# Sample tokens' expert values gathered row by row, beside a dense value sweep over the prompt tokens alone

**Profile.** How to read it: one execution, slowest core, us unless ns; L and a number is a source line. 1 busy time by engine, 2 the same in 40 slices (tenths; PEclk the granted TensorE clock), 3 DMA queues, 4 the chain that set the end, 5 groups by cost and what they waited for, 6 DMA issues and landing times. The chain is left out here.

```text
span 4893.3 us, 114306 instructions
## 1 busy us (share of the span) xinstructions
PE 4684.4 (96%) x49481; PEld 3652.4 (75%) x49481; DVE 3220.1 (66%) x6336; ACT 2204.5 (45%) x3067; POOL 739.8 (15%) x354
## 2 busy tenths in 40 slices
PE   7999999999989999999996799999999899999998
PEld 4677789995537777899964477779997577778997
DVE  3695778546365967686455487777744487677844
ACT  3575343443215763434442277333343377434343
POOL 0362000004003630000010066000001156000000
PEclk8999999999989999999996699999999899999999
DMA  3444444445374444444441344444444344444443
GB/s 115 125 160 159 147 151 145 156 159 173 110 283 122 156 160 147 152 147 153 160 137 46 96 154 161 152 150 148 148 160 136 109 143 160 155 147 152 144 160 126
DMA packets 286871, 717.26 MB, mean 147 GB/s; under 512 B 25795, under 2 KB 103444, under 8 KB 285348
## 3 DMA queue, kind: packets, MB, share of 16 engines
q1 hardware_dynamic: 286374, 709.95, 43.6%
HBM read 679.19 MB, written 30.67 MB: 145 GB/s over the span
## 5 line engine op out<-in xcount | busy, mean ns | idle before, releaser
L1722 DVE SCALAR_TENSOR_TENSOR b_lo<-raw,b_hi 128x1024 f16<-128x1024 f32 x800 | 980.2, 1225 | 895.0 <-ACT b_hi L1531 889.6
L1531 ACT ACTIVATE b_hi<-raw 128x1024 f16<-128x1024 f32 x800 | 842.9, 1054 | 1028.4 <-PE ps L1644 1028.4
L1623 PE MATMUL ps<-x_hi,b_hi 128*128 128x320 f16 x4608 | 1273.2, 300 | 23.4 <-DVE x_lo L254 23.0
L1624 PE MATMUL ps<-x_lo,b_hi 128*128 128x320 f16 x4608 | 1273.7, 300 | 0.0
L1641 PE MATMUL ps<-w_hi,b_lo 128*128 128x256 f16 x4096 | 1118.2, 273 | 0.0
L1641 PE MATMUL ps<-w_lo,b_hi 128*128 128x256 f16 x4096 | 1118.0, 273 | 0.0
L1641 PE MATMUL ps<-w_hi,b_hi 128*128 128x256 f16 x4096 | 1117.7, 273 | 0.0
L1644 PE MATMUL ps<-w_lo,b_hi 128*128 128x64 f16 x4096 | 789.3, 193 | 0.0
L1644 PE MATMUL ps<-w_hi,b_lo 128*128 128x64 f16 x4096 | 789.3, 193 | 0.0
L1644 PE MATMUL ps<-w_hi,b_hi 128*128 128x64 f16 x4096 | 789.0, 193 | 0.0
L1611 POOL TENSOR_TENSOR b_lo<-raw,b_hi 128x1024 f16<-128x1024 f32 x288 | 617.1, 2143 | 829.2 <-ACT b_hi L1529 829.2
(11 more groups left out here) (282 smaller groups left out, 6925.4 us busy)
## 6 DMA issues: line engine op xcount, KB each, us to landing
raw<-in_peer_uT SPq DMA_DIRECT2D x512, 512.0 KB, 3.3
raw<-in_peer_v SPq DMA_DIRECT2D x512, 512.0 KB, 3.3
raw<-in_peer_w_q SPq DMA_DIRECT2D x64, 512.0 KB, 4.0
w_in<-in_ret_w_in SPq DMA_DIRECT2D x48, 512.0 KB, 5.0
w_in<-in_sgu_w_in SPq DMA_DIRECT2D x32, 512.0 KB, 7.6
s_in<-in_state_ret SPq DMA_DIRECT2D x32, 512.0 KB, 5.6
out<-s_new SPq DMA_DIRECT2D x32, 512.0 KB, 3.9
w_in<-in_gla_w_in SPq DMA_DIRECT2D x24, 512.0 KB, 4.7
```

The costliest lines, as they stand in the source:

```text
L1531: nc.scalar.activation(b_hi[:, p], raw[:, p], ACT.Copy, scale=scale_of(n)).then_inc(s.hi, 1)
L1623: nc.tensor.matmul(dst, b_hi[:, p, k, :], x_hi[:, k, :], start=(k == 0), stop=False)
L1624: nc.tensor.matmul(dst, b_hi[:, p, k, :], x_lo[:, k, :], start=False, stop=False)
L1722: nc.vector.scalar_tensor_tensor(out=b_lo[:, p].rearrange("p k e -> p (k e)"), in0=raw[:, p].rearrange("p k e -> p (k e)"), scalar=scale_o ...
```

**Old kernel.**

- time, median of 3 runs: 4892.38 us (4886.06 to 4898.32)
- span of the profiled execution: 4893.3 us
- TensorE (PE) busy: 4684.4 us, 96%
- VectorE (DVE) busy: 3220.1 us, 66%
- ScalarE (ACT) busy: 2204.5 us, 45%
- GpSimd (POOL) busy: 739.8 us, 15%
- moved by DMA: 717.26 MB, mean 147 GB/s
- load of a v block (512 KB), issue to landing: 3.3 us

**Computes.**

```python
def peer_block(xb, w_q, keys_a, keys_b, u_tab, v_tab):
    t_ = xb.shape[0]
    q = (xb @ w_q).reshape(t_, PEER_HEADS, PEER_QDIM)
    qa, qb = jnp.split(q, 2, axis=-1)
    sa, ia = lax.top_k(jnp.einsum('thd,kd->thk', qa, keys_a), PEER_TOPK)
    sb, ib = lax.top_k(jnp.einsum('thd,kd->thk', qb, keys_b), PEER_TOPK)
    cand = (sa[..., :, None] + sb[..., None, :]).reshape(t_, PEER_HEADS, PEER_TOPK * PEER_TOPK)
    s, ci = lax.top_k(cand, PEER_TOPK)
    expert = (jnp.take_along_axis(ia, ci // PEER_TOPK, axis=-1) * PEER_NKEYS
              + jnp.take_along_axis(ib, ci % PEER_TOPK, axis=-1))
    gate = jax.nn.softmax(s.astype(F32), axis=-1)
    u = jnp.take(u_tab, expert, axis=0)
    h = jax.nn.gelu(jnp.einsum('thkd,td->thk', u, xb).astype(F32))
    v = jnp.take(v_tab, expert, axis=0)
    return jnp.einsum('thk,thkd->td', (gate * h).astype(xb.dtype), v)
...
for i in range(DEPTH):
    ...
    x = layer_norm(DN_ALPHA * x + h, p['ln_g'][i, 0], p['ln_b'][i, 0])
    f = peer(x, p['peer_w_q'][i], p['peer_keys_a'][i], p['peer_keys_b'][i], p['peer_u'][i], p['peer_v'][i])
    x = layer_norm(DN_ALPHA * x + f, p['ln_g'][i, 1], p['ln_b'][i, 1])
```

**Modification.** The v sweep works on the 256 prompt tokens only. For the 64 sample tokens the activations go to DRAM; GpSimd issues, in each layer, 64 indirect DMAs that fetch 128 single activations each and 64 that fetch 128 chosen rows of v each (512 KB); VectorE adds each of the 64 tiles of rows, scaled, into one accumulator, and eight matmuls fold it into PSUM. The gates of the prompt tokens are scattered once, 32 groups of 8 tokens and 128 keys, from u block 56 on; what u makes after a group is gated when it is made. The u and v sweeps no longer interleave. VectorE makes the low part of every v block, and shares those of the u blocks after the 72nd block with GpSimd.

```diff
 ORDER = (2, 0, 1)
 GT = 8
-GROUPS = T // GT
-CHOOSE_AT = 72
+GROUPS = PROMPT // GT
+CHOOSE_AT = 67
 POOL_TO = 72
 EXP_AT, TURN_AT, LISTS_AT = 50, 51, 53
+GATES_AT = 56
+PICKS = PH * PK * SAMPLE // 128
+CHUNK = 16
+BUFS = 6
 U_SCALE, V_SCALE, G_SCALE = 64.0, 16.0, 16.0
...
-        order = [("q", n) for n in range(2 * PH)]
-        order += [("u", c) for c in range(HALF)] + [("u", c) for c in range(HALF + REUSE, NK)]
-        for k in range(REUSE):
-            order += [("v", HALF - REUSE + k), ("u", HALF + k)]
-        order += [("v", c) for c in range(HALF - REUSE)] + [("v", c) for c in range(HALF, NK)]
+        order = [("q", n) for n in range(2 * PH)] + [("u", c) for c in range(NK)] + [("v", c) for c in range(NK)]
         total = len(order)
-        first_u, last_u = 2 * PH, order.index(("u", HALF + REUSE - 1))
-        u_order = [c for kind, c in order if kind == "u"]
-        v_order = [c for kind, c in order if kind == "v"]
...
+        first_u, first_v = 2 * PH, 2 * PH + NK
         def by_pool(n):
-            return n < POOL_TO
+            if n < POOL_TO:
+                return True
+            return n < first_v and (n - POOL_TO) % 2 == 0
...
-        start_1, start_2 = first_u + HALF, last_u + 1
-        after = {}
-        for j in range(GROUPS):
-            after.setdefault(start_1 + j * 56 // GROUPS, []).append(j)
-            after.setdefault(start_2 + j * 56 // GROUPS, []).append(GROUPS + j)
-        G_BANKS = ((7, 0, 1), (7, 5, 6))
-        SCORE_BANKS = (0, 1, 2, 3, 4, 7)
-        H_BANK = 5
+        after = {first_u + GATES_AT + 2 * j: j for j in range(GROUPS)}
+        made = [GATES_AT + 2 * j + 1 for j in range(GROUPS)]
+        first_gated = made[0]
+        G_BANKS = (0, 2, 6)
+        SCORE_BANKS = (0, 1, 2, 3, 6, 7)
+        H_BANK = 4
         score_after = {4 * g + 5: g for g in range(PH // 2)}
-        slots = NK - REUSE
+        elem_at = {first_v + 5 + q: q for q in range(PICKS)}
+        add_at = {first_v + 16 + q * 27 // 16: q for q in range(PICKS)}
+        row_at = {n + 1: q + BUFS for n, q in add_at.items() if q + BUFS < PICKS}
...
-            acts = sb("acts", [128, slots, T], ctx=ctx)
-            w_hi = sb("w_hi", [128, RING, T], F16, ctx=ctx)
-            w_lo = sb("w_lo", [128, RING, T], F16, ctx=ctx)
+            w_hi = sb("w_hi", [128, RING, PROMPT], F16, ctx=ctx)
+            w_lo = sb("w_lo", [128, RING, PROMPT], F16, ctx=ctx)
+            lists_T = sb("lists_T", [128, 3, PROMPT], F16, ctx=ctx)
+            fresh = sb("fresh", [128, RING, PROMPT], ctx=ctx)
+            stage = sb("stage", [128, 2, CHUNK, SAMPLE], ctx=ctx)
+            own = sb("own", [128, 2, D], ctx=ctx)
+            acc = sb("acc", [128, D], ctx=ctx)
+            ids_row = sb("ids_row", [128, PICKS], U32, ctx=ctx)
+            ids_el = sb("ids_el", [128, PICKS], U32, ctx=ctx)
+            gate_s = sb("gate_s", [128, PICKS], ctx=ctx)
+            h_s = sb("h_s", [128, PICKS], ctx=ctx)
...
+            h_out = (s.h_out0, s.h_out1)
+            el_sem = (s.el0, s.el1, s.el2, s.el3, s.el4, s.el5, s.el6, s.el7)
+            row_sem = (s.row0, s.row1, s.row2, s.row3, s.row4, s.row5)
...
+            rows = [own[:, 0, :], own[:, 1, :], x_flat[:, 0:D], x_flat[:, D:2 * D]]
+            rows += [stage[:, m].rearrange("p c t -> p (c t)") for m in range(2)]
...
-                sp.wait_ge(s.mult, 2 * GROUPS)
+                sp.wait_ge(s.mult, GROUPS)
+                sp.wait_ge(s.acc, PICKS)
                 sp.dma_start(x_T[:], x_spill).then_inc(s.spill, 16)
...
+                def gated_high(c):
+                    act.wait_ge(s.mult, GROUPS)
+                    if c >= first_gated:
+                        act.wait_ge(s.gated, c - first_gated + 1)
+                    nc.scalar.copy(w_hi[:, c % RING], acts[:, c, :]).then_inc(s.w_hi, 1)
...
                     c = order[n][1]
-                    k = u_order.index(c)
+                    bank, part = H_BANK + c % 2, gated(c)
                     act.wait_ge(s.blk, n + 1)
-                    if slot(c) >= CHOOSE_AT:
+                    if c >= CHOOSE_AT:
                         act.wait_ge(s.low, 1)
-                    if c in range(HALF, HALF + REUSE):
-                        act.wait_ge(s.w_hi, c - HALF + 1)
-                        act.wait_ge(s.w_lo, c - HALF + 1)
-                    nc.scalar.activation(acts[:, slot(c), :], ps[:, H_BANK + k % 2, 0:T], ACT.Gelu_apprx_tanh,
+                    if c >= first_gated + RING:
+                        act.wait_ge(s.gated, c - RING - first_gated + 1)
+                    if part:
+                        nc.scalar.activation(fresh[:, c % RING, 0:part], ps[:, bank, 0:part], ACT.Gelu_apprx_tanh,
+                                             scale=1.0 / U_SCALE)
+                    if part < PROMPT:
+                        nc.scalar.activation(acts[:, c, part:PROMPT], ps[:, bank, part:PROMPT], ACT.Gelu_apprx_tanh,
+                                             scale=1.0 / U_SCALE)
+                    m = c // CHUNK
+                    if m >= 2:
+                        act.wait_ge(h_out[m % 2], 16 * (m // 2))
+                    nc.scalar.activation(stage[:, m % 2, c % CHUNK, :], ps[:, bank, PROMPT:T], ACT.Gelu_apprx_tanh,
                                          scale=1.0 / U_SCALE).then_inc(s.gelu, 1)
+                def store_h(m):
+                    act.wait_ge(s.gelu, CHUNK * (m + 1))
+                    nc.scalar.dma_start(h_dram[:, CHUNK * m:CHUNK * m + CHUNK, :], stage[:, m % 2]
+                                        ).then_inc(h_out[m % 2], 16)
+                def rest(j):
+                    act.wait_ge(s.grp, j + 1)
+                    nc.scalar.copy(acts[:, made[j]:NK, tokens(j)],
+                                   group(j)[:, :, made[j]:NK].rearrange("p t a -> p a t")).then_inc(s.rest, 1)
...
+                    if n - 1 in after:
+                        rest(after[n - 1])
                     if kind == "u":
                         gelu(n)
+                    if first_u < n <= first_v and (n - first_u) % CHUNK == 0:
+                        store_h((n - first_u) // CHUNK - 1)
...
             @block.gpsimd
             def _(pool):
+                values = io["peer_v"].rearrange("c e d -> (c e) d")
+                h_flat = h_dram.rearrange("e c (t o) -> (e c t) o", o=1)
+                def row(q):
+                    pool.wait_ge(s.ids, 1)
+                    nc.gpsimd.indirect_dma_start(
+                        out=rows[q % BUFS], out_offset=None, in_=values,
+                        in_offset=bass.IndirectOffsetOnAxis(ap=ids_row[:, q:q + 1], axis=0)
+                    ).then_inc(row_sem[q % BUFS], 16)
+                def element(q):
+                    nc.gpsimd.indirect_dma_start(
+                        out=h_s[:, q:q + 1], out_offset=None, in_=h_flat,
+                        in_offset=bass.IndirectOffsetOnAxis(ap=ids_el[:, q:q + 1], axis=0)
+                    ).then_inc(el_sem[q // 8], 16)
                 for n in range(total):
+                    if n == first_v - 2:
+                        pool.wait_ge(s.grp, GROUPS)
+                        for q in range(4):
+                            row(q)
+                    if n == first_v + 5:
+                        pool.wait_ge(s.h_out0, 16 * (NK // CHUNK // 2))
+                        pool.wait_ge(s.h_out1, 16 * (NK // CHUNK // 2))
+                        for q in range(4, BUFS):
+                            row(q)
+                    if n in elem_at:
+                        element(elem_at[n])
+                    if n in row_at:
+                        pool.wait_ge(s.acc, row_at[n] - BUFS + 1)
+                        row(row_at[n])
                     if n == RING:
                         nm.offset(pool, s)
                     if by_pool(n):
...
                     for f in range(KT):
                         for m, (vv, ww) in enumerate(((b_hi, w_hi), (b_hi, w_lo), (b_lo, w_hi))):
-                            lhs, g = vv[:, p, f, :], k % RING
-                            nc.tensor.matmul(ps[:, f // 2, 256 * (f % 2):256 * (f % 2) + 256], lhs, ww[:, g, 0:PROMPT],
-                                             start=(begin and m == 0 and f % 2 == 0), stop=(end and m == 2),
-                                             skip_group_check=True)
-                            last = nc.tensor.matmul(ps[:, 4, SAMPLE * f:SAMPLE * f + SAMPLE], lhs, ww[:, g, PROMPT:T],
-                                                    start=(begin and m == 0 and f == 0), stop=(end and m == 2),
-                                                    skip_group_check=True)
+                            last = nc.tensor.matmul(ps[:, f // 2, 256 * (f % 2):256 * (f % 2) + 256], vv[:, p, f, :],
+                                                    ww[:, c % RING, :], start=(begin and m == 0 and f % 2 == 0),
+                                                    stop=(end and m == 2), skip_group_check=True)
```

(205 more changed lines are left out.)

7 lines of the change are left out of this document (1 added, 6 removed).

**Predicted.** TensorE bounds the v sweep before; afterwards VectorE and DMA come near it, so a block takes 2.95 us: 47 us saved a layer, some 52 with the scatter, about 210 in four, giving 4680 us (4550 to 4850 in 8 of 10 cases).

**After the run.** Run time went down by 7.2%.

The changed kernel takes 4540.4 us, median of 4 runs (4530.3 to 4548.6), beside 4889.2 us before: a ratio of 0.9278, with a 95% interval of 0.9258 to 0.9299. The profiled execution has a span of 4539.7 us.

The account below looks back on a forecast made before the run.

Parts of the forecast that it names:

- TensorE alone would need 2.6 us a block and end near 4520 us: v sweep: dropping the 64-column matmuls saves 0.7 us a block; with the scatter 370 us in all, if only TensorE counted.
- Two limits rise to meet TensorE, so a block takes 2.95 us: v sweep: VectorE near 2.35 us and DMA at 2.55 us and more come close to TensorE's 2.6 us, so 2.95 us.
- A gather costs DMA as much as a load of the same bytes, with single elements unknown beside it: DMA in the v sweep: 1.6 us of loads a block plus 0.95 us of gathers, 2.55 us and more with elements.
- VectorE near 2.35 us a block: v sweep: 1.23 us, about 0.4 for the narrower w_lo, and a row addition of about 1.23 every second block or so.
- Three buffers leave little slack when loads land late: v block buffers: little slack for late loads, a reason to take 2.95 us a block instead of TensorE's 2.6 us.
- The scatter saves about 5 us in a layer: Gate scatter: 80 groups at 0.3 to 0.4 us each become 32 of twice the keys, about 5 us saved a layer.
- The other side, a kernel stopped by GpSimd's issues (5020 us): v sweep: slow indirect issues or delayed v loads hold VectorE at row additions; 3.6 us a block; any slowdown had chance 0.13.

**Why the forecast had the bound right and the size wrong.**

The main cause of the outcome: TensorE bounded the sweep over the value blocks before the change and still bounds it after, and the change took the 64 sample columns out of its 24 pairs of matmuls for each block. A block went from 3.32 to 2.62 us; over 128 blocks and four layers that is 358 us. A cheaper scatter adds 35 us, stalls take 29 us back and the time between the sweeps 14 us, which brings it to about the 349 us saved. With such 64-column matmuls put back, gathers and all, the changed kernel took 4875.1 us: 335 us of the gain were gone.

Point by point:

- **TensorE alone would need 2.6 us a block and end near 4520 us.** Right. Without gathers and additions the kernel took 4510.6 us, with 2.62 us for each block and no gap.
- **Two limits rise to meet TensorE, so a block takes 2.95 us.** This step failed. It added 0.33 us to each of 128 blocks, 42 us in a layer and 169 us in four; the runs show 0 us in the median block and 7 us of stalls in a layer, 29 us in four. The difference, 140 us, is about what the forecast of 4680 us missed by. Its inference was that engines and queues busy for nine tenths of the time or more delay every block. They don't here: from 750 to 850 us VectorE was busy for 84.87 us and DMA for 0.90 of the time, and TensorE had no gap. With all 64 row additions but no gathers the kernel took 4505.4 us, no more than without them (4510.6 us). In these runs work that ran ahead of TensorE cost nothing until a block was so late that TensorE had no other in hand.
- **A gather costs DMA as much as a load of the same bytes, with single elements unknown beside it.** About right. From 750 to 850 us the gathers' queue took 33.3% of DMA's time for 11.64 MB and the loads' queue 56.6% for 19.71 MB, 2.9% for a megabyte in both. That is 0.9 us of a block for the gathers, elements included, where the forecast had 0.95 us for the rows alone, and 2.4 us in all, not 2.55 us and more.
- **VectorE near 2.35 us a block.** A little high: 84.87 us busy in 100 us is 2.2 us a block.
- **Three buffers leave little slack when loads land late.** Right in kind: ScalarE waited for loads for 110.7 us of 350 us, where before the change it waited for TensorE alone, and one load took 7.5 us beside two gathers. It was oversized: gathers with the additions cut to 8 columns took 4521.7 us, 11 us more than neither; both in full took 4540.4 us, 30 us more. So the residue belongs to the two together: late loads begin the stalls and an addition that stands ahead of a low part lengthens them. The runs with the additions cut spread over 17 us, and short additions change when gathers are issued, so the split between the two is rough.
- **The scatter saves about 5 us in a layer.** It saved about 9 us: a group had taken 0.48 us of TensorE, not 0.3 to 0.4 us. And moving it counts for more than that. With the sample columns left out of the old kernel, and its gates still scattered inside the value sweep, VectorE was busy for 50.00 of 50 us there and the kernel took 4578.8 us. The columns alone gave 308 us of the 356 us possible; about 30 us of the rest were waits for VectorE, 7 to 8 us in a layer, which went when the scatter left that sweep.
- **The other side, a kernel stopped by GpSimd's issues (5020 us).** It didn't come. An issue took 1.25 us for elements and 0.9 to 2.4 us for rows, 108.20 us of the 150 us in which both ran, and GpSimd had nothing else to do in the sweep. The median block stayed at 2.62 us, where this rival had 3.6 us.

What was lost after the sweep, 3 to 5 us in a layer, was not forecast. It is there without gathers too (416.2 us from the last value matmul to the next layer, where the kernel before had 413.0 us), so the gathers are not its cause. It is there in part with only the sample columns left out of the old kernel (334.1 us behind the second layer, where that kernel had 328.1 us, but 413.5 against 413.0 us behind the first), so the other edits are not its whole cause either. These are single traces, and the cause stays open.

**What to carry to other kernels.**

Where one engine is busy all the time and the others feed it through a few buffers, take its own time for the block as the likeliest new time as long as every other load stays below it, and put the risk into the range rather than into each block: here shares of 0.85 and 0.90 on two feeders left TensorE without a gap for 100 us, and cost 2% of the sweep in all. Then ask which engine is next once the bound falls, stretch by stretch: here VectorE's gates, left where they were, would have kept 7 to 8 us of the 90 us that the columns give in a layer. Rows that only a fifth of a kernel's tokens need are worth fetching one by one when the dense engine is the bound and DMA has room.

**What the runs showed of the hardware.**

- Gathered rows of 4 KB took as much of DMA's time as plain loads of the same bytes: from 750 to 850 us 33.3% for 11.64 MB, single elements of 4 bytes included, beside 56.6% for 19.71 MB of loads. With the sample columns put back, where DMA had more room, it was a third more: 35.0% for 9.64 MB beside 42.6% for 15.73 MB.
- A gather of 512 KB took 4.7 to 9.0 us from issue to landing, 6.9 us in the median, beside a stream of loads. The Trainium skill, DMA: Bandwidth & Descriptors, section "Anatomy of one DMA — SWDGE (gpsimd) path", fits a DMA issued by GpSimd with 2.0 us plus its bytes over 436 GB/s. For 512 KB that would be 3.2 us, an estimate. Beside the stream no gather was that short, in any run (4.1 us at least), and no run here has a gather by itself.
- VectorE's low part of 1024 elements took 1222 ns between 700 and 1000 us, with gathers issued beside it, and 1225 ns before the change: GpSimd's issuing didn't slow it. The mean of 1235 ns from 650 us on comes from one low part of 2.77 us in the sweep over u, beside a low part that GpSimd made itself.
